# The last norm of a decoder layer: scaling on ScalarE, shift added by the storing DMA

### What is the reference?

```
def _layernorm(x, gain=None, bias=None):
    mu = jnp.mean(xf, axis=-1, keepdims=True)
    var = jnp.mean(jnp.square(xf - mu), axis=-1, keepdims=True)
    y = (xf - mu) * lax.rsqrt(var + LN_EPS)
    y = y * gain + bias
...
    h = _modulate(x, sh2, sc2)
    y = _sq_relu_mlp(h, w_ff1, w_ff2)          # 2048 -> 8192 -> 2048
    x = _layernorm(ALPHA * x + g2 * y, ln2_g, ln2_b)
```

### What was edited?

For rows 0 to 6, ScalarE computes (x - mean) / deviation in place, in one instruction over 2048 columns, and VectorE multiplies the result by the gain in one instruction, placed behind the first block of the next row that VectorE handles in that pass. The shift is no longer added on VectorE: during the MLP SyncE writes it into the output's rows 0 to 6 (seven copies of 1 MB from device memory to device memory, each behind a given block), and GpSimd's queue stores rows 0 to 6 with a DMA that adds to what stands in the output. Row 7 is normalised by VectorE and stored by SyncE as before.

```diff
# act_program
             for j in range(8):
                 sqrt_var(24 + j + 1, j)
+                if j < 7:
+                    e.wait_ge(row_ready, 8 + j + 1)
+                    e.activation(out=xr[j][:, :], in_=xr[j][:, :], func=AF.Identity, scale=rstd[:, j:j + 1], bias=nmr[:, j:j + 1]).then_inc(on_done, 1)
# dve_program
+            def scale_row(j):
+
+                e.wait_ge(ln2_in, 32)
+                e.wait_ge(on_done, j + 1)
+                tt(xr[j][:, :], xr[j][:, :], ln2[0], ALU.mult).then_inc(row_scaled, 1)
+
             def finish_row(j):
-                e.wait_ge(ln2_in, 32)
                 for c in range(2):
...
                         if nb == 3:
                             row_var(j)
                             row_norm(j)
-                            finish_row(j)
+                            if j == 7:
+                                finish_row(j)
+                        elif j > 0 and (j >= 4 and nb == 0 or j < 4 and nb == 2):
+                            scale_row(j - 1)
# pool_program, after the last weight load
+            e.wait_ge(shift_stored, 112)
+            for j in range(7):
+                e.wait_ge(row_scaled, j + 1)
+                for c in range(2):
+                    cs = slice(c * 1024, (c + 1) * 1024)
+                    e.dma_start(out=outv[:, j, cs], in_=xr[j][:, cs], accum_op=ALU.add).then_inc(out_stored, 16)
# sp_program
+            for j, nm in enumerate((("f1", 1, 2, 0), ("f1", 1, 8, 0), ("f2", 1, 0, 0), ("f2", 1, 2, 0), ("f1", 2, 2, 0), ("f1", 2, 8, 0), ("f2", 2, 0, 0))):
+                e.wait_ge(*full(nm))
+                dma(outv[:, j, :], ln2_b.broadcast_to([128, D]), shift_stored)
             e.wait_ge(*full(("f1", 3, 15, 1)))
             dma(ln2[0], ln2_g.broadcast_to([128, D]), ln2_in)
             dma(ln2[1], ln2_b.broadcast_to([128, D]), ln2_in)
-            for n in range(16):
-                j, cs = n // 2, slice(n % 2 * 1024, n % 2 * 1024 + 1024)
+            for n in range(2):
+                cs = slice(n * 1024, n * 1024 + 1024)
                 e.wait_ge(ob_done, n + 1)
-                e.dma_start(out=outv[:, j, cs], in_=xr[j][:, cs]).then_inc(out_stored, 16)
-            e.wait_ge(out_stored, 256)
+                e.dma_start(out=outv[:, 7, cs], in_=xr[7][:, cs]).then_inc(last_stored, 16)
+            e.wait_ge(last_stored, 32)
+            e.wait_ge(out_stored, 224)
```

More of the change, by code:

```diff
@@ L446, in build @@
         out_stored = sem("out_stored")
+        shift_stored = sem("shift_stored")
+        row_scaled = sem("row_scaled")
+        last_stored = sem("last_stored")
         vstep = sem("vector_step")
```

### Where does the old version spend its time?

How to read it: one execution, slowest core, us unless ns; L and a number is a source line. 1 busy time by engine, 2 the same in 40 slices (tenths; PEclk the granted TensorE clock), 3 DMA queues, 4 the chain that set the end, 5 groups by cost and what they waited for, 6 DMA issues and landing times.

```text
span 2024.8 us, 25658 instructions; the slowest of 8 cores (2008.6 to 2024.8 us)
## 1 busy us (share of the span) xinstructions
PE 1768.5 (87%) x9568; PEld 857.4 (42%) x9568; DVE 888.7 (44%) x1475; ACT 465.7 (23%) x705; POOL 85.4 (4%) x165
## 2 busy tenths in 40 slices
PE   0125599898999998999999999999999999999993
PEld 0124344454444443444445444444444444444441
DVE  3782445665544422322566753311232113311588
ACT  2138266423544311111026110011000110011000
POOL 0000000000000000000000000000000000000000
PEclk9996799998988999999999999999999999999996
DMA  9556964688755899887827798575346443465521
GB/s 187 131 117 99 217 136 64 100 129 146 121 110 102 147 202 195 137 147 137 163 46 110 118 146 123 81 114 82 52 74 104 72 74 58 70 101 79 117 86 73
DMA packets 45481, 231.21 MB, mean 114 GB/s; under 512 B 5424, under 2 KB 9904, under 8 KB 21344
## 3 DMA queue, kind: packets, MB, share of 16 engines
q0 software_dynamic: 23184, 168.31, 52.9%
q1 hardware_dynamic: 22176, 61.26, 10.9%
HBM read 379.89 MB, written 16.78 MB: 196 GB/s over the span
## 4 chain that ended last, share of the span: by engine, by line
PE 73%; DVE 11%; DMA 8%; issue 4%; ACT 3%; SPq 0%; DVEq 0%; ACTq 0%; POOLq 0%
PE bank L475 66%; DVE s_arena L868 6%; PE bank L534 3%; DMA s_arena<-x_prev 3%; DVE s_arena L876 2%; DMA s_arena<-spill 2%; DMA s_arena<-x_own 1%; DMA s_arena<-w_u 1%; DVE s_stat L881 1%; PE bank L570 1%; DMA spill<-s_arena 1%; DVE s_rstat L1118 1%; ACT s_arena L665 1%; PE bank L568 1%; PE bank L482 1%
## 5 line engine op out<-in xcount | busy, mean ns | idle before, releaser
L475 PE MATMUL bank<-s_arena 128*128 128x512 bf16 x6688 | 1471.3, 382 | 20.5 <-DVE s_arena L868 17.4
L475 PEld LDWEIGHTS bank<-s_arena 128*128 128x128 bf16 x6688 | 656.5, 98 | 810.9 <-issue 45.3
L868 DVE TENSOR_TENSOR s_arena<-s_arena 128x512 f32<-128x512 f32 (+11 forms) x361 | 274.3, 773 | 67.7 <-DMA s_arena<-spill 29.5
L868 DVE TENSOR_TENSOR s_arena<-bank,s_arena 128x512 f32<-128x512 f32 (+2 forms) x208 | 145.0, 710 | 254.3 <-PE bank L475 228.0
L840 ACT ACTIVATE s_modbc<-bank 128x512 bf16<-128x512 f32 x128 | 76.7, 600 | 701.6 <-PE bank L475 671.5
L868 DVE TENSOR_TENSOR s_arena<-s_modbc 128x512 bf16<-128x512 bf16 x128 | 54.4, 426 | 326.1 <-ACT s_modbc L840 323.3
L868 DVE TENSOR_TENSOR s_arena<-s_arena,bank 128x512 f32<-128x512 f32 x64 | 44.0, 688 | 247.5 <-ACT s_arena L822 137.6
L482 PE MATMUL bank<-s_identb,s_arena 128*128 128x128 bf16 x384 | 32.6, 253 | 116.5 <-ACT s_arena L665 116.5
L534 PE MATMUL bank<-s_arena 128*128 128x512 bf16 x512 | 120.7, 395 | 15.0 <-DMA s_arena<-w_u 14.7
L822 ACT ACTIVATE s_arena<-bank 128x512 f32<-128x512 f32 x64 | 38.1, 597 | 204.5 <-PE bank L475 177.2
L534 PEld LDWEIGHTS bank<-s_arena 128*128 128x128 bf16 x512 | 50.8, 101 | 76.7 <-issue 24.4
(11 more groups left out here) (110 smaller groups left out, 758.4 us busy)
## 6 DMA issues: line engine op xcount, KB each, us to landing
s_arena<-w_ff POOLq DMA_DIRECT2D x64, 1024.0 KB, 10.9
s_arena<-w_adh POOLq DMA_DIRECT2D x32, 1024.0 KB, 14.2
s_arena<-w_ada POOLq DMA_DIRECT2D x16, 1024.0 KB, 16.6
s_arena<-x_own SPq DMA_DIRECT2D x16, 1024.0 KB, 16.0
s_arena<-x_prev SPq DMA_DIRECT2D x8, 1024.0 KB, 13.7
s_arena<-w_u POOLq DMA_DIRECT2D x8, 1024.0 KB, 24.7
s_arena<-w_gb POOLq DMA_DIRECT2D x8, 1024.0 KB, 11.7
spill<-s_arena SPq DMA_DIRECT2D x32, 256.0 KB, 7.8
```

The costliest lines, as they stand in the source:

```text
L475: ins = e.matmul(bk[:, 0:ncol], lhsT=lhs(kc), rhs=rhs(kc), start=(kc == 0), stop=(kc == nk - 1))
L868: return e.tensor_tensor(out=out, in0=a, in1=b, op=op)
```

### How fast was the old version?

| | us |
|---|---|
| time, median of 3 runs (range) | 2021.06 (2020.33 to 2022.12) |
| the profiled execution's own time | 2026.3 |
| its span on the slowest core | 2024.8 |
| spans of the eight cores | 2008.6 to 2024.8 |
| TensorE busy (matmuls) | 1768.5 (87%) |
| VectorE busy | 888.7 (44%) |
| ScalarE busy | 465.7 (23%) |
| share of the 16 DMA engines, software queue of GpSimd | 52.9% |
| share of the 16 DMA engines, hardware queue of SyncE | 10.9% |

### What did the forecast say?

VectorE, working alone after TensorE's last matmul, was taken to bound the end; cheaper rows 0 to 6 would move the profiled end from 2024.8 to 2005.3 us, 19.5 off. Forecast 2003 us, range 1999 to 2012.

### What happened to the run time?

The kernel now needs 0.98% less time.

| | before | after |
|---|---|---|
| time on one chip, median (us) | 2021.59 | 2002.34 |
| ratio to before, 95% interval | | 0.9902 (0.9882 to 0.9921) |
| span of the profiled core (us) | 2024.8 (core 4) | 2000.8 (core 5) |
| from TensorE's last matmul to the end of the span, range over the eight cores (us) | 33.3 to 33.6 | 13.4 to 13.7 |

The time is 19.25 us shorter (2021.59 - 2002.34). Medians are over all executions, while ratios leave out those in which one die ran at a lower granted clock and longer (one of the changed kernel's four, 2043.76 us), so a ratio is not exactly the quotient of two medians. The last row of the table is each core's span less the end of its last matmul in the timeline, from one profiled execution of each kernel; it became about 20 us shorter on every core.

What follows compares the result with a forecast made beforehand.

Steps and rivals of the forecast that it cites:

- What bounds the end: After TensorE's last matmul at 1991.4 us, VectorE works alone for 33 us; its four-block row costs 15.98 us against TensorE's 13.7.
- The sum: Rows 0 to 6 swap 5.17 us for about 2.4 on VectorE; end moves from 2024.8 to 2005.3, 19.5 us off.
- ScalarE's pass: ScalarE's norm pass of 2.1 us per row fits under the next row's first block on VectorE, 2.4 us.
- The prefills: Seven added 1 MB copies in the MLP should be hidden, as TensorE waits for no weights in its second half.
- The adding stores: Row 6's store, issued near 1988.7 us with until 2005, would land near 2000 to 2003 at the weight loads' 10.9 us.
- The other way: Adding stores of 1 MB taking 16 us or more end near 2036, time about 2033 us; slower was given 0.10.

### Why was the prediction right?

It was right in the time (2003 us forecast, 2002.34 measured) and in the mechanism. Its sum took 19.5 us off the path, and 19.25 were measured. Taken from the median known at the time, 2021.06 us, the sum gives 2001.6; no step stands for the 1.4 us up to the 2003, so that the forecast came within 0.7 us is partly chance. Point by point:

**What bounds the end.** The prediction said that behind TensorE's last matmul VectorE works alone, because a row of four blocks costs it 15.98 us and TensorE delivers one in 13.7. In the changed kernel VectorE never again waits for TensorE from row 0's last block on, so what a row costs it counts in full. The measured main cause of the gain is just this: VectorE's time per row fell from 15.98 to 13.08 us, seven rows of that are 7 x 2.90 = 20.3 us, and the stretch from the last matmul to the end fell from 33.3 to 33.6 us to 13.4 to 13.7 on all eight cores. The same stretch answered to what VectorE was given: with one more instruction of two tensors per row (2.40 us) it was 30.2 to 30.4 us, with one more of two scalars (1.39 us with its gap) 23.1 to 23.6, and with VectorE's old work under the new stores 33.3 to 33.4.

**The sum.** It took 2.4 us for the multiplication (2.29 measured), 13.2 us for a row of four blocks (13.08), 8.3 for a row of two (8.17, from 1919.65 to 1927.82 us), and 13.9 us from the last matmul to the end (13.5 on the profiled core). The overestimates of 0.1 us per row come from the multiplication. Over seven rows that is 0.8 us, of which nearly half was lost again: VectorE had two extra gaps of 0.3 to 0.4 us (at 1939.8 and 1987.4) where the kernel before had one (at 1949.1). What causes them the traces don't show.

**ScalarE's pass.** It was said to fit under the next row's first block. It does, but only just: ScalarE ended at 1981.29 us and VectorE's block at 1981.30. That was closer than the 2.1 against 2.4 us of the prediction, which left out the 0.1 to 0.2 us of handover.

**The prefills.** Hidden, as forecast: in the stretch of the seven copies TensorE's only waits, 3.5 us as in the kernel before, are for VectorE and none is for weights, and a kernel without the copies had the same end.

**The adding stores.** This was the doubt, and no row gave a price; the weight loads' 10.9 us for 1 MB stood in for it. Measured were 6.6 us for each half of a row, against 3.5 for a plain store by the same queue. The two halves overlap, so a row is through in under 10 us. The other way, 16 us a row and an end near 2033 us, did not occur. With plain stores and no prefill the end of the kernel did not move (13.4 to 13.7 us after the last matmul), so the cost of adding is wholly off the path.

**What had not been said.** The gain belongs to neither half of the change alone. The norm's end has four operations per element: subtract the mean, multiply by 1/deviation, multiply by the gain, add the shift. VectorE did them in two passes of two operations, and what it pays for is mostly the pass: two half-row instructions of two operations take 2 x 1.28 = 2.56 us, one whole-row instruction of one operation 2.29. Taking the first two away (ScalarE) leaves two operations that each have a tensor as operand, two passes, and 3 us are gained; taking the last away (the DMA) leaves, as the kernel was tried, a pass of 1.345 us and one of 2.29, and 10 us are gained, 7 of them by that pass's faster kind of instruction (30.3 us against 23.2 after the last matmul, with two passes in both); with both, one pass is left and the full 20 us appear. These parts add up to 3 + 10 = 13, and 7 us belong to the combination.

**What is left.** The 13.5 us on the profiled core are 1.7 until VectorE starts the last block, 2.4 for that block, 1.1 for the norm's small steps, 5.2 for row 7's gain and shift and 3.1 for its store. VectorE's arrears are nearly gone; the rest belongs to row 7, which the change left as it was.

### What carries over to other kernels?

When an engine works alone behind the last matmul, count its time per row against the rate at which rows arrive: every us saved per row on a saturated engine came back once for each row here (20 us from seven rows). Count passes over the data, not operations: here operations moved away paid in full only when a whole pass went with them, and it took two helpers at once (ScalarE and the adding DMA) before the second pass went. The slower way to store cost nothing here, because its last transfer had landed before the row that stays on the main engine was done: 1994.2 against 1997.7 us.

### What did the runs show that was not expected?

An adding store costs about twice a plain one: 6.6 us for 512 KB against 3.5 from the same queue (SyncE's plain store 2.7). With a row's two halves issued some 2.6 us apart instead of together, in the kernel with VectorE's old work under the new stores, they landed in 5.7 us (5.4 to 6.4). GpSimd itself is busy 0.86 us with each (12.1 us for the fourteen; the records of two overlap, so their mean of 1.02 is too long), against 0.53 for the plain one. The 16 DMA engines pay more: the queue's packets for the same 7.34 MB filled 53.0% of the last 86 us of the changed kernel, about 45 us, against 19.7% of 93 us, about 18, with plain stores. The two rows, from the group lists of the changed kernel and of the one with plain stores, from 1915 us to the end:

```profile
L1344 POOL DMA_DIRECT2D out<-s_arena x14 | 12.1, 1022 | 96.9 <-DVE s_arena L874 96.9
```

```profile
L1343 POOL DMA_DIRECT2D out<-s_arena x14 | 7.4, 532 | 101.0 <-DVE s_arena L874 101.0
```

Neither GpSimd nor the DMA engines had much else to do there, so it did not matter; in a kernel that still loads weights at that point it would have to be counted. That was not tried.
